# A two-layer hybrid decoder step on one core: the order of the small steps between the mixer's products

**Profiler page.** The page is one execution under the profiler, slowest core; times in us unless marked ns, Lnnn a source line. Parts: engine busy times, 40 slices in busy tenths (PEclk is TensorE's granted clock), DMA queues, the critical chain, the costliest instruction groups (busy, mean ns, idle before and its releaser), DMA issues.

```text
span 1283.4 us, 25789 instructions
## 1 busy us (share of the span) xinstructions
PE 1257.4 (98%) x10262; PEld 1234.7 (96%) x10262; DVE 897.7 (70%) x1565; ACT 591.1 (46%) x823; POOL 104.5 (8%) x193
## 2 busy tenths in 40 slices
PE   6999999999999999999999999999999999999999
PEld 6999999989998999999999999999999989999999
DVE  6777556877658977775567776577775688777755
ACT  5444343544346444443444443455434455444443
POOL 1000001065000000000000001002720000000000
PEclk9999999999999999999999999999998999999999
DMA  7455756533333545545545556554333336555554
GB/s 271 156 178 190 241 202 232 195 123 123 132 107 129 201 170 195 193 167 208 198 153 195 192 168 241 199 182 147 116 111 129 110 136 214 179 194 168 192 197 165
DMA packets 40707, 224.56 MB, mean 175 GB/s; under 512 B 6848, under 2 KB 12288, under 8 KB 15392
## 3 DMA queue, kind: packets, MB, share of 16 engines
q1 hardware_dynamic: 29088, 205.19, 45.8%
q10 hardware_dynamic: 11072, 15.91, 3.7%
q0 software_dynamic: 480, 2.54, 0.6%
HBM read 215.70 MB, written 10.19 MB: 176 GB/s over the span
## 4 chain that ended last, share of the span: by engine, by line
PE 88%; DVE 6%; ACT 2%; issue 1%; DMA 1%; ACTq 1%; POOL 0%; DVEq 0%; SPq 0%; POOLq 0%
PE bank L332 27%; PE bank L333 25%; PE bank L334 25%; DVE wlo L313 2%; PE bank L1023 1%; PE bank L1134 1%; DVE cv L860 1%; PE bank L1709 1%; ACT whi L308 1%; PE bank L1152 1%; PE bank L935 1%; ACTq L1079 1%; DMA x<-xT 0%; PE bank L678 0%; PE bank L1619 0%
## 5 line engine op out<-in xcount | busy, mean ns | idle before, releaser
L332 PE MATMUL bank<-xh,whi 128*128 128x264 f32 x2032 | 594.8, 293 | 10.6 <-DVE xl L2563 8.7
L333 PE MATMUL bank<-xl,whi 128*128 128x264 f32 x2032 | 577.8, 284 | 0.0
L334 PE MATMUL bank<-xh,wlo 128*128 128x264 f32 x2032 | 577.3, 284 | 0.0
L313 DVE TENSOR_TENSOR wlo<-raw,whi 128x2048 fp32r<-128x2048 f32 (+2 forms) x248 | 437.9, 1771 | 39.2 <-ACT whi L308 38.0
L332 PEld LDWEIGHTS bank<-xh,whi 128*128 128x128 f32 x2032 | 384.9, 189 | 16.2 <-DVE wlo L2556 8.7
L333 PEld LDWEIGHTS bank<-xl,whi 128*128 128x128 f32 x2032 | 385.2, 190 | 0.1
L334 PEld LDWEIGHTS bank<-xh,wlo 128*128 128x128 f32 x2032 | 383.0, 188 | 0.0
L308 ACT CAST whi<-raw 128x2048 fp32r<-128x2048 f32 (+1 forms) x191 | 355.0, 1860 | 35.7 <-PE bank L334 24.2
L332 PE MATMUL bank<-hh,whi 128*128 128x264 f32 x704 | 201.1, 286 | 1.9 <-DVE wlo L313 1.9
L334 PE MATMUL bank<-hh,wlo 128*128 128x264 f32 x704 | 200.6, 285 | 0.0
L333 PE MATMUL bank<-hl,whi 128*128 128x264 f32 x704 | 199.5, 283 | 0.0
(11 more groups left out here) (396 smaller groups left out, 1384.6 us busy)
## 6 DMA issues: line engine op xcount, KB each, us to landing
raw<-stream SPq DMA_DIRECT2D x193, 1024.0 KB, 4.8
states<-states ACTq DMA_DIRECT2D x4, 1024.0 KB, 4.9
out_dns<-states ACTq DMA_DIRECT2D x8, 512.0 KB, 4.0
raw<-stream SPq DMA_DIRECT2D x2, 512.0 KB, 6.6
kc<-kct ACTq DMA_DIRECT2D x2, 512.0 KB, 5.3
vc<-vct ACTq DMA_DIRECT2D x2, 512.0 KB, 6.1
out_ks<-kcache POOLq DMA_DIRECT2D x2, 508.0 KB, 4.0
out_vs<-vcache POOLq DMA_DIRECT2D x2, 508.0 KB, 6.3
```

The source lines that it names most:

```text
L313: return nc.vector.tensor_tensor(slot(wlo, r, lo, hi), slot(raw, r, lo, hi), slot(whi, r, lo, hi).bitcast(F32), ALU.subtract)
L332: nc.tensor.matmul(out, wh, mh, start=start, stop=False)
L333: nc.tensor.matmul(out, wh, ml, start=False, stop=False)
L334: return nc.tensor.matmul(out, wl, mh, start=False, stop=stop)
```

**Timings so far.**

| | before |
|---|---|
| time, median of 3 | 1280.95 us |
| the profiled execution | 1285.2 us, span 1283.4 us |
| PE busy | 1257.4 us (98%) |
| DVE, ACT, POOL busy | 897.7, 591.1, 104.5 us |
| chain that ended last, by engine | PE 88%, DVE 6%, ACT 2%, issue 1%, DMA 1% |
| granted TensorE clock, mean | 0.996 |

**Computes.**

```python
def hybrid_layer(x, pos, lw, buf_k, buf_v, dn_state, conv_buf, is_prompt):
    h = x + 0.5 * swiglu_ffn(rms_norm(x, lw['ffn1_norm']), lw['ffn1_w_gate_up'], lw['ffn1_w_down'])
    u = rms_norm(h, lw['mix_norm'])
    aq, ak, av, dn_raw, dn_z, dn_b, dn_a, gate_a, gate_d = split_in(u @ lw['w_in'])
    ...   # attention: norm, rope, banded softmax with sinks; conv, silu, l2 norm of q, k
    if is_prompt:
        o_d, S = gdn_chunked(dq, dk, dvv, g, beta, S0)
    else:
        o_d, S = gdn_recurrent(dq, dk, dvv, g, beta, dn_state.astype(f32))
    ...
    h = h + (jax.nn.sigmoid(gate_a) * br_a + jax.nn.sigmoid(gate_d) * br_d) @ lw['w_out']
    y = h + 0.5 * swiglu_ffn(rms_norm(h, lw['ffn2_norm']), lw['ffn2_w_gate_up'], lw['ffn2_w_down'])
```

**Modification.** The slots of many steps move. The second chunk's query-key product gets a bank of its own (`CB[0][1]`) where it shared `BA_` with the first chunk. The turn of the value tokens goes to the other bank of its pair. Eight-sample chains move to earlier slots, and the predictions of the second half of the states are made in tiles 33 and 34 rather than 34 and 35. The scaled rows for the second chunk's decay are made ahead of a convolution's tanh on ScalarE. The zeros of a scratch tensor in DRAM are written by two GpSimd DMAs where ScalarE issued eight. In the cold stage one unit's low part is split before, not after, the gate arithmetic of tile 5. No product is added or left out.

```diff
@@ dve_gate_up / unit
                 nc.vector.tensor_tensor(tile_of(gbuf, j), banks[2 * j][:, 0:N], rs[:, :], ALU.mult).then_inc(glu_g.sem, 1)
+                if cold and isinstance(f, int) and f == 5:
+                    split()
+                    split = lambda: None
                 finish(f, j, split)
@@ pe_win
-                if i in (34, 35):
-                    pe_pred(L, 1, 8 * (i - 34) + k)
+                if i == 33 and k >= KT // 2:
+                    pe_pred(L, 1, 2 * k - KT)
+                    pe_pred(L, 1, 2 * k - KT + 1)
+                if i == 34:
+                    pe_pred(L, 1, KT + k)
@@ pe_pred
-                TE.wait_ge(v_dn.sem, v_dn.at(L, "S2", 3))
+                TE.wait_ge(v_dn.sem, v_dn.at(L, "o", 1))
@@ scratch
-        def act_zero_dram(L):
...
+        def pool_zero_dram():
             for c in range(2):
+                GE.dma_start(matrices(t_dram, c), pair[:, :].unsqueeze(1).to_broadcast([P, H, P])).then_inc(d_zero, 16)
@@ pe_Z
+            if c == 0 and lv == LEV_FIRST:
+                TE.wait_ge(a_dn.sem, a_dn.at(L, "PT", 1))
@@ query products
-        QKB = BA_
+        QKB = (BA_, CB[0][1])
...
             if c:
-                TE.wait_ge(a_dn.sem, a_dn.at(L, "PT", 0))
+                TE.wait_ge(a_dn.sem, a_dn.at(L, "B", 0))
@@ pe_v_turn
-            TE.wait_ge(v_dn.sem, v_dn.at(L, "T", c, 6))
-            pe_turn(L, c, lambda h: cvt("v", h)[:, tok(c)], CB[c][1], "v tok", (v_conv, ("silu", 2)))
+            TE.wait_ge(v_dn.sem, v_dn.at(L, "Y", c, 6))
+            pe_turn(L, c, lambda h: cvt("v", h)[:, tok(c)], CB[c][0], "v tok", (v_conv, ("silu", 2)))
@@ pe_slot (slots before -> after)
-            if s == 35:
+            if s == 36:
                 pe_PT(L, 0)
-            if s == 36:
+            if s == 33:
                 pe_qk_product(L, 1)
-            if s == 47:
+            if s == 46:
                 pe_sample_spread(L)
                 pe_s_turn(L)
-            if s == 56:
+            if s == 55:
                 pe_v_turn(L, 1)
-            if s == 60:
+            if s == 61:
                 pe_o1(L)
@@ act_slot
             if s == 26:
+                act_decay_lhs(L, 1)
                 act_conv(L, 1)
-            if s == 27:
-                act_decay_lhs(L, 1)
-            if s == 35:
+            if s == 37:
                 act_PT(L, 0)
+            if s == 74:
+                act_od(L)
             if s == 75:
                 act_gate(L, 7)
-                act_od(L)
@@ dve_slot
-            if s == 36:
+            if s == 35:
                 dve_qk(L, 1)
-            if s == 71:
+            if s == 69:
                 dve_delta(L, 1)
                 dve_d_parts(L, 1)
             if s == 73:
-                dve_onorm_sample(L)
+                dve_od_sample(L)
                 dve_oa(L)
             if s == 75:
-                dve_od_sample(L)
                 dve_od(L)
...
```

More of the change, by code:

```diff
@@ L640, in build @@
         rmat, pvs, oas = [place(n, 32) for n in ("rmat", "pvs", "oas")]
-        prod, qsq = place("prod", 64), place("qsq", 64)
+        pair = place("pair", 128)
+        prod, qsq = pair[:, 0:64], pair[:, 64:128]
         smax, snm, sden, sesk, srec = [place(n, 1) for n in ("smax", "snm", "sden", "sesk", "srec")]
@@ L1071, in matrices @@
             return bass.AP(t[c].tensor, 0, [[P, P], [HSTEP, H], [1, P]])
-        def act_zero_dram(L):
-            SE.wait_ge(ready0, 9)
-            half = P // 2
+        def pool_zero_dram():
             for c in range(2):
-                for h in range(H):
-                    SE.dma_start(bass.AP(t_dram[c].tensor, h * HSTEP, [[P, P], [half, 2], [1, half]]),
-                                 prod[:, :].unsqueeze(1).to_broadcast([P, 2, half])).then_inc(d_zero, 16)
+                GE.dma_start(matrices(t_dram, c), pair[:, :].unsqueeze(1).to_broadcast([P, H, P])).then_inc(d_zero, 16)
         def act_A_out(L, c):
@@ L1112, in pool_T_out @@
             if L == 0 and c == 0:
-                GE.wait_ge(d_zero, 128)
+                GE.wait_ge(d_zero, 32)
             GE.wait_ge(g_mix.sem, g_mix.at(L, "solved", c))
@@ L1183, in pe_qk_product @@
             for h in range(H):
-                mm = TE.matmul(hs(QKB, h), cvt("q", h)[:, tok(c)], kraw(c, h), start=True, stop=True)
+                mm = TE.matmul(hs(QKB[c], h), cvt("q", h)[:, tok(c)], kraw(c, h), start=True, stop=True)
             mm.then_inc(pe_dn.sem, pe_dn.mark("qk", c))
@@ L1190, in dve_qk @@
             for h in range(H):
-                VE.scalar_tensor_tensor(out=hs(M[c]["P"], h), in0=hs(QKB, h), scalar=rkq[:, 40 + 4 * c + h:41 + 4 * c + h],
+                VE.scalar_tensor_tensor(out=hs(M[c]["P"], h), in0=hs(QKB[c], h), scalar=rkq[:, 40 + 4 * c + h:41 + 4 * c + h],
                                         in1=hs(M[c]["P"], h), op0=ALU.mult, op1=ALU.mult).then_inc(v_dn.sem, v_dn.mark("P", c, h))
         def pe_PT(L, c):
-            pe_turn(L, c, lambda h: hs(M[c]["P"], h), QKB, "PT", (v_dn, ("P", c, 3)))
+            pe_turn(L, c, lambda h: hs(M[c]["P"], h), QKB[c], "PT", (v_dn, ("P", c, 3)))
         def act_PT(L, c):
             SE.wait_ge(pe_dn.sem, pe_dn.at(L, "PT", c))
-            SE.copy(M[c]["P"][:, :], QKB[:, :]).then_inc(a_dn.sem, a_dn.mark("PT", c))
+            SE.copy(M[c]["P"][:, :], QKB[c][:, :]).then_inc(a_dn.sem, a_dn.mark("PT", c))
         def pe_v_turn(L, c):
-            TE.wait_ge(v_dn.sem, v_dn.at(L, "T", c, 6))
-            pe_turn(L, c, lambda h: cvt("v", h)[:, tok(c)], CB[c][1], "v tok", (v_conv, ("silu", 2)))
+            TE.wait_ge(v_dn.sem, v_dn.at(L, "Y", c, 6))
+            pe_turn(L, c, lambda h: cvt("v", h)[:, tok(c)], CB[c][0], "v tok", (v_conv, ("silu", 2)))
         def dve_bV(L, c):
@@ L1207, in dve_bV @@
             VE.wait_ge(a_dn.sem, a_dn.at(L, "K", c))
-            VE.tensor_tensor(hd4(M[c]["B"][:, :]), hd4(CB[c][1][:, :]), bc(hbs[:, 4 * c:4 * c + 4], P),
+            VE.tensor_tensor(hd4(M[c]["B"][:, :]), hd4(CB[c][0][:, :]), bc(hbs[:, 4 * c:4 * c + 4], P),
                              ALU.mult).then_inc(v_dn.sem, v_dn.mark("bV", c))
@@ L1466, in pe_q_stats @@
                 TE.wait_ge(a_at.sem, a_at.at(L, "q sq", 3))
-                TE.wait_ge(a_dn.sem, a_dn.at(L, "PT", 1))
+                TE.wait_ge(a_dn.sem, a_dn.at(L, "PT", 0))
             s3 = sq4.rearrange("p (h t) -> p h t", h=4)
@@ L1952, in pe_slot @@
                 pe_q_rope(L, 0)
+            if s == 34:
                 pe_B(L, 1)
-            if s == 35:
+            if s == 33:
+                pe_qk_product(L, 1)
+            if s == 36:
                 pe_PT(L, 0)
-            if s == 36:
-                pe_qk_product(L, 1)
             if s == 38:
@@ L2010, in pe_slot @@
                 pe_o_turn(L)
+            if s == 71:
                 pe_onorm(L)
@@ L2013, in pe_slot @@
                 pe_outer(L, 0)
-            if s == 75:
+            if s == 73:
                 pe_o_spread(L)
@@ L2061, in dve_slot @@
                 dve_q_stats(L)
-            if s == 46:
+            if s == 45:
                 dve_s_scores(L)
@@ L2069, in dve_slot @@
                 dve_z(L)
-            if s == 47:
+            if s == 46:
                 dve_s_soft(L)
+            if s == 48:
+                dve_s_probs(L)
             if s == 49:
-                dve_s_probs(L)
                 dve_bV(L, 0)
@@ L2082, in dve_slot @@
                     dve_scores(L, 2 * p + 1)
-            if s == 48:
+            if s == 47:
                 dve_sample_kq(L, "k")
@@ L2094, in dve_slot @@
                 dve_qS(L)
-            if s == 60:
+            if s == 61:
                 dve_o1(L)
-            if s == 62:
+            if s == 63:
                 dve_onorm(L)
+            if s == 64:
                 dve_oscale(L)
@@ L2105, in dve_slot @@
                 dve_oT(L, 1)
-            if s == 71:
+            if s == 69:
                 dve_delta(L, 1)
                 dve_d_parts(L, 1)
+            if s == 71:
+                dve_onorm_sample(L)
                 dve_den(L)
             if s == 73:
-                dve_onorm_sample(L)
+                dve_od_sample(L)
                 dve_oa(L)
             if s == 75:
-                dve_od_sample(L)
                 dve_od(L)
@@ L2135, in dve_slot @@
                 dve_state(L, 0)
-            if s == 74:
+            if s == 72:
                 dve_o_diag(L)
@@ L2201, in act_slot @@
             if s == 61:
+                act_states_in(L, 1)
+            if s == 62:
                 act_onorm(L, 0)
                 act_onorm(L, 1)
-                act_states_in(L, 1)
             if s == 66:
@@ L2226, in act_slot @@
                 act_q_sq(L, 2)
-            if s == 38:
+            if s == 39:
                 act_PT(L, 1)
@@ L2242, in act_slot @@
                 act_K(L, 1)
-            if s == 32:
+            if s == 34:
                 act_B(L, 1)
@@ L2266, in pool_slot @@
                 pool_k(L)
-            if s == 73:
```

(4 more changed lines are left out.)

**Predicted.** The prediction took TensorE to bound the kernel where the change acts. Gains of 6.0 us (four named waits), 1.5 us (smaller waits) and 1.6 us (cold stage) sum to 9.1 us, giving 1272.0 us, range 1267.5 to 1277.5.

**After the run.** Faster: a run takes 0.89% less time than it did.

The changed kernel took 1270.01 us (median of six, 1269.76 to 1271.5) against 1281.07 us; the ratio is 0.9911 with an interval of 0.9898 to 0.9923. The forecast of 1272.0 us and its range held.

What follows compares the result with a forecast made beforehand.

Steps and rivals of the forecast that it cites:

- TensorE bounds the kernel, so only its idle time can be given back: Late in the mixer TensorE is busy 147.59 of 150 us; only its standstills at too-early steps can be won, new waits lost.
- 6.0 us from four named waits, 1.5 us from smaller ones: In both layers' mixers: turn 2.1, second product 1.2, decay product 1.4, DeltaNet low part 1.3 us; sample chains estimated 1.5 us.
- 1.6 us in the cold stage: Cold stage: a low part split before the gate arithmetic begins 1.8 us sooner, removing one of two low-part waits, 1.6 us.
- The writes of zeros lie on no path: Scratch tensor's zeros: their writes only change queues and lie on no path, so no gain was counted.
- The strongest way to the other side: Second-half predictions reach TensorE before states load, and delayed cold-stage gate arithmetic stops the next unit: some 6 us per layer, 1284 us.

**Why the forecast held, and where its sum was wrong.**

The main cause is the one forecast: steps of the mixer that stopped TensorE in too early a slot no longer do. With the mixer's moves alone the kernel took 1271.87 us at full clock against 1280.8, 8.9 of the 10.9 us; the trace has 4.3 us in the first mixer and 4.2 us in the second once the clock is left out. But the forecast of 9.1 us was put together from one term that was somewhat small, one that did not exist, and one that was missing. That the 1.6 us that did not come and the 2.4 to 2.7 us that the forecast left out partly cancel is luck; the number is closer than its terms.

**"TensorE bounds the kernel, so only its idle time can be given back": right.** Its 10262 matmuls were the same, the stretch without a moved step lasted as long as before (383.2 us between the marks of the two mixers' ends and starts), and what was lost again was lost by new waits of TensorE, as forecast: in the mixers the other engines took the moved steps at the price of 1.5 us of such waits, while in the cold stage VectorE had no room for the split that came sooner.

**"6.0 us from four named waits, 1.5 us from smaller ones": the mechanism right, the size 7.5 for 8.5 us.** The four waits went: the turn of the first chunk's products, the second chunk's product, the decay product and the low part of the DeltaNet output, 6.2 us of idle time. Of the smaller ones 2.4 us went (`m0K` from 1.3 to 0.6, `rmat` 1.1 and `otok` 0.6), so the estimate of 1.5 us is the term that was too small. New ones of 1.5 us came: where TensorE waited for the low part of the DeltaNet output it now waits for the evacuation of the last gate tile, 1.2 us where it was 0.6, and there is a new wait of 0.9 us for the softmax on ScalarE. In all, the waits in the mixers fell from 9.8 to 2.7 us, 7.1 us of idle time, and the mixers became 8.5 us shorter. The surplus of 1.4 us nearly covers the new waits, as the forecast had it: a stall costs more than its idle row. With the second chunk's product, the turn and the decay rows moved alone, waits of 1.1 + 0.6 + 0.8 = 2.5 us in each layer went and each mixer became 3.0 us shorter. The trace of the kernel before shows where such a surplus sits, at the turn (start us, us, engine, line, operation):

```profile
285.35 0.28 PE L334 MATMUL bank<-xh,wlo 128*128 128x264 f32 x1
286.71 0.66 PE L1023 MATMUL bank<-con,m0P 128*128 128x128 f32 x4 [1.08 <-DVE m0P L1191]
```

Matmuls like the first one start 0.12 us apart ahead of the wait, but each is counted busy for 0.28 us. The next start came 1.36 us later, so 1.24 us were lost where the idle row has 1.08; and the four matmuls behind the wait took 0.66 us where four of the same shape without a wait took 0.60 us.

**"1.6 us in the cold stage": wrong, none that shows.** With only the zeros moved the first mixer started at 214.5 us, and with the split as well at 214.5 us; TensorE's wait in the stage went from 1.6 to 1.5 us. The step that failed was to price the split alone and not what stood behind it in VectorE's program. The split took 2.29 us, and the gate arithmetic of the tile began at 53.76 us where it had begun at 52.02. Timeline of VectorE in the changed kernel, from the split that came sooner to the next one:

```profile
51.55 2.29 DVE L313 TENSOR_TENSOR wlo<-raw,whi 128x2048 fp32r<-128x2048 f32 x1 [1.03 <-ACT whi L308]
53.76 0.42 DVE L452 SCALAR_TENSOR_TENSOR tbuf<-tbuf,gbuf 128x264 f32<-128x264 f32 x1
...
59.15 2.29 DVE L313 TENSOR_TENSOR wlo<-raw,whi 128x2048 fp32r<-128x2048 f32 x1
```

ScalarE, in between, waited for that arithmetic with the copy that stands ahead of the next unit's high part (before, the copy came at 53.49 and the high part at 53.81 us):

```profile
55.22 0.41 ACT L518 CAST hh<-tbuf 128x264 fp32r<-128x264 f32 x1 [3.38 <-DVE tbuf L458]
55.54 1.91 ACT L308 CAST whi<-raw 128x2048 fp32r<-128x2048 f32 x1
```

So the next low part ended at 61.4 us, later than the 60.5 of before, and TensorE, now 1.8 us ahead, waited 1.5 us for it. Doing the same to the next tile moved the wait to the tile after that, 1.5 us again, and the kernel stayed at 1270.1 to 1270.4 us. In both orders that were tried the order decided only which tile waits; that the work of ScalarE and VectorE for a unit sets the wait itself is a reading of these timelines and was not tried.

**"The writes of zeros lie on no path": wrong, 2.4 to 2.7 us.** They lay on no path as data. But the eight issues of ScalarE stood in its program ahead of the next unit's high part: 6.80 us, of which 1.9 us reached TensorE in the profiled run. With GpSimd writing them, and nothing else changed, the kernel took 1278.13 us at full clock against 1280.8, and with ScalarE writing the same bytes in two issues of 1.05 us together it took 1278.2 to 1278.4 us. So it was the time that ScalarE spent issuing and not the traffic; the two issues also had longer rows (512 for 256 bytes), so what made an issue long stays open. The Trainium skill ("DMA: Bandwidth & Descriptors", section "Issuing engines are not separate DMA queues") says that another issuing engine saves only the sequencer's time, "which is usually small relative to the DMA itself". One issue agrees, 0.68 us beside the 5.5 us to landing (medians); but eight in a row, 6.80 us, held up the next instruction of ScalarE's program, and that was what counted.

**The strongest way to the other side: half of it happened.** The second half's predictions did not reach TensorE before their states were loaded; the changed kernel's list of waits has none for them. The delayed gate arithmetic of the cold stage did stop the next unit, for 1.5 us and not for more, which is why that term of the sum came to nothing.

What stays open: how the remaining 1.3 us of each mixer is shared among the sample chains, the value turn's bank and the output's steps was not tried one by one.

**What to carry to other kernels.**

In a kernel that one engine bounds, list that engine's waits by what releases them and move the waiting step a slot later or its releaser a slot sooner; here the idle rows understated what such stalls cost, 7.1 us for 8.5. Before an operation is moved ahead in an engine's program, follow what now stands behind it to the next hand-over: if all of it feeds the same chain, the wait is only handed on. Count the issues of DMAs as work of the engine that issues them, whatever their data is for.

**What the runs showed of the hardware.**

The granted clock was the largest difference between equal runs. Executions of the kernel before with a mean clock of 1.000 took 1280.6 to 1281.6 us, those at 0.995 1286.1 us. The profiled one had two stretches at half clock (1.2 of 2.4 GHz). The first began just behind the 1.9 us wait in the first down stage. With the query products and decay rows alone the wait there was 2.3 us and a fall followed too; with the mixer's moves alone the waits there were 1.0 and 0.8 us and none followed.

The second began at 963 us, in the second mixer. In the run with the zeros alone one came in the first mixer, at 330 us, behind four microseconds without a wait, the last before it being of 0.5 us for `rmat` at some 324 us (a line of TensorE's timeline, then windows):

```profile
327.07 1.90 PE L1564 MATMUL bank<-pts,vc 128*128 128x8 f32 x16
```

```profile
326.00:330.00 4.00, 4.00 (x37) 0.99 0.00 0
330.00:334.00 4.00, 4.00 (x21) 0.50 0.80 266
```

The busy share reads full on either side, while the count of matmuls in 4 us drops from 37 to 21. All six half-clock stretches that the seven traces have inside a mixer began within about 1 us of the end of this step, the 16 matmuls of the samples' probabilities with their values (1.90 us): in the kernel before, with the zeros alone, with the zeros in two issues, with the mixer's moves alone, and twice with the low part of one more unit split sooner on top of the changed kernel. In the last two of these kernels the wait for `rmat` no longer exists, and the list of TensorE's waits is empty for the 25 us ahead of each of their three falls. So the waits that the change removes did not bring those three on. In the profile of the changed kernel the same 16 matmuls ran without a fall in both layers; whether they are the cause was not tried.

The Trainium skill ("TensorE: Matmul & The Clock Gate", section "What's actually happening") has the clock at 1.2 GHz after idle time and at 2.4 GHz when busy; the stretch behind the wait agrees, the ones in the mixers came where these rows, in which the ends of matmuls are modelled, show no idle time. Of the changed kernel's six runs four read 1.000 and two 0.999. Of the kernel before's six times of the same comparison four lie within 1280.6 to 1281.2 us, as its full-clock runs do, and in another session six of nineteen read 1.000; so no run shows that the change made the falls rarer.
